# Weight loads and splits ahead of stores and residual loads in a two-layer encoder kernel

### Which function is being tuned?

```python
h = rms_norm(x, attn_norm_g)
q, k, v = split(h @ w_qkv, 3); q, k = rotary(q), rotary(k)     # 8 heads, 2 x 64 wide, V 128 wide
a = softmax(q1 @ k1.T) - lam * softmax(q2 @ k2.T)
x = x + (rms_norm(a @ v, subln_g) * 0.8) @ w_o
x = x + conv_ffn(rms_norm(x, ffn_norm_g[0]))
b, c, u = split(rms_norm(x, conv_norm_g) @ w_in, 3)
x = x + (b * dwconv3(c * u)) @ w_out
x = x + conv_ffn(rms_norm(x, ffn_norm_g[1]))
out = rms_norm(x, final_norm_g)
# conv_ffn(h): u = dwconv3(h @ w_up) + bias; (silu(gate) * val) @ w_down
```

### Which lines change?

In the QKV stage, the loads of the weight tiles of heads 0, 1 and 6 are put ahead of stores of the heads before, and ScalarE splits one tile each ahead of `q_hi` and `v_hi` of head 0 and ahead of `k_hi(0)`. In the conv output, five of the seven loads of the residual come behind the load of the third weight tile. In the first pair of each up stage, S4 runs ahead of S3, with the waits that go with it, and GpSimd makes `up_lo` of the first pair after the split of the last weight tile instead of before it.

```diff
-            for a in range(2):
-                qkv_head(a, a)
+            for n in (2, 3, 4, 5):
+                load_tile(sp, n, n % 2)
+            store_q(0)
+            load_tile(sp, 6, 0)
+            store_v(0)
+            store_k(0)
+            load_tile(sp, 7, 1)
+            store_q(1)
+            store_v(1)
             load_tile(sp, 8, 0)
+            store_k(1)
             sp.wait_ge(k_st, 32)
             load_k(0, 0)
             load_tile(sp, 9, 1)
...
-            qkv_head(HEADS - 2, 0)
-
-            for n in (T_WO - 1, T_WO, T_WO + 1):
+            for n in range(T_WO - 4, T_WO - 1):
+                load_tile(sp, n, n % 2)
+            store_q(HEADS - 2)
+            load_tile(sp, T_WO - 1, (T_WO - 1) % 2)
+            store_v(HEADS - 2)
+            store_k(HEADS - 2)
+
+            for n in (T_WO, T_WO + 1):
                 load_tile(sp, n, n % 2)
...
                         load_tile(sp, base + kt + 2, kt % 2, down_cols(base + kt + 2))
+                    if g == 2 and kt == 0:
+                        for t in range(3, KT):
+                            x_load(t)
...
                 sp.wait_ge(cyl, KT)
-                for kt in range(1, KT):
+                for kt in (1, 2):
                     x_load(kt)
...
-                    pe.wait_ge(f["out"], nth(g, "out", 3 * p + 3))
-                    up_product(g, p, O_S3, range(KP)).then_inc(f["mm"], 1)
-                    up_product(g, p, O_S4, range(KP)).then_inc(f["mm"], 1)
+                    pe.wait_ge(f["out"], nth(g, "out", 3 * p + (3 if p else 2)))
+                    for o in (O_S3, O_S4) if p else (O_S4, O_S3):
+                        if p == 0 and o == O_S3:
+                            pe.wait_ge(f["out"], nth(g, "out", 3))
+                        up_product(g, p, o, range(KP)).then_inc(f["mm"], 1)
...
-                        if j == 2:
+                        if j == 2 and h:
                             q_hi(h)
                             v_hi(h)
-                        split_hi(act, pair * 3 + (c + 2) // 2, c % 2)
+                        if h != 1 or j:
+                            split_hi(act, pair * 3 + (c + 2) // 2, c % 2)
...
+                    if h == 0:
+                        q_hi(h)
+                        v_hi(h)
+                        split_hi(act, 2, 1)
                     k_hi(h)
...
-                dve.wait_ge(F["mm"], nth(g, "mm", 7 * p + 5))
+                dve.wait_ge(F["mm"], nth(g, "mm", 7 * p + (5 if p else 6)))
...
                     if kt == KT - 3:
+                        up_lo(g, 0, 0)
                         first_lo(g)
...
-                    if kt == 4:
-                        up_lo(g, 0, 0)
```

### Where does the old version spend its time?

The page is one execution under the profiler, slowest core; times in us unless marked ns, Lnnn a source line. Parts: engine busy times, 40 slices in busy tenths (PEclk is TensorE's granted clock), DMA queues, the critical chain, the costliest instruction groups (busy, mean ns, idle before and its releaser), DMA issues.

```text
span 2379.3 us, 26048 instructions
## 1 busy us (share of the span) xinstructions
PE 2308.8 (97%) x10260; PEld 1875.0 (79%) x10260; DVE 1398.4 (59%) x1311; ACT 991.9 (42%) x1116; POOL 1142.5 (48%) x711
## 2 busy tenths in 40 slices
PE   8899989999999999999999999998999999999997
PEld 6688857777777888888888778887788888888886
DVE  7566799999466555556423654455665555563224
ACT  5111168888455444444312442234444444442112
POOL 1122213333477777765222787652877777732221
PEclk9999999999999999999999999999999999999999
DMA  3553374451322222223522322224222222234222
GB/s 131 167 174 127 133 203 108 105 131 33 130 98 80 80 83 91 85 80 109 192 92 91 110 80 71 71 100 166 83 95 80 80 80 82 94 125 168 92 80 94
DMA packets 79381, 254.23 MB, mean 107 GB/s; under 512 B 8608, under 2 KB 8992, under 8 KB 79264
## 3 DMA queue, kind: packets, MB, share of 16 engines
q1 hardware_dynamic: 79264, 252.63, 32.6%
HBM read 184.44 MB, written 68.16 MB: 106 GB/s over the span
## 4 chain that ended last, share of the span: by engine, by line
PE 73%; issue 14%; DVE 6%; ACT 3%; POOL 2%; DMA 1%; SPq 0%; POOLq 0%; DVEq 0%; ACTq 0%
PE PS L306 24%; PE PS L837 15%; PE PS L838 15%; PE PS L839 15%; DVE nb L1393 2%; POOL Wst L291 2%; PE PS L727 1%; PE PS L748 1%; PE PS L735 1%; PE PS L728 1%; DVE X L1412 1%; ACT X L1061 1%; DMA Wraw<-weights 1%; ACT At L1056 1%; PE PS L757 1%
## 5 line engine op out<-in xcount | busy, mean ns | idle before, releaser
L839 PE MATMUL PS<-XB,U 128*128 128x512 f32 x1556 | 605.4, 389 | 0.0
L837 PE MATMUL PS<-XB,U 128*128 128x512 f32 x1532 | 596.5, 389 | 3.5 <-DVE XB L1440 2.2
L838 PE MATMUL PS<-XB,U 128*128 128x512 f32 x1532 | 596.0, 389 | 0.0
L291 POOL TENSOR_TENSOR Wst<-Wraw,Wst 128x1024 fp32r<-128x1024 f32 (+1 forms) x87 | 206.1, 2371 | 676.9 <-ACT Wst L285 676.9
L306 PE MATMUL PS<-H,Wst 128*128 128x512 f32 x2070 | 470.5, 389 | 3.5 <-POOL Wst L291 3.1
L306 PEld LDWEIGHTS PS<-H,Wst 128*128 128x128 f32 x2070 | 388.2, 188 | 85.4 <-POOL Wst L291 3.4
L839 PEld LDWEIGHTS PS<-XB,U 128*128 128x128 f32 x1556 | 292.0, 188 | 60.4
L837 PEld LDWEIGHTS PS<-XB,U 128*128 128x128 f32 x1532 | 287.5, 188 | 65.7 <-DVE XB L1440 3.2
L838 PEld LDWEIGHTS PS<-XB,U 128*128 128x128 f32 x1532 | 287.5, 188 | 59.5
L1764 POOL TENSOR_TENSOR U<-U1f,U 128x2048 fp32r<-128x2048 f32 x56 | 259.0, 4625 | 8.6 <-POOL U2f L1738 0.9
L285 ACT ACTIVATE Wst<-Wraw 128x1024 fp32r<-128x1024 f32 (+1 forms) x87 | 88.4, 1019 | 386.4 <-DMA Wraw<-weights 386.3
(11 more groups left out here) (186 smaller groups left out, 3383.0 us busy)
## 6 DMA issues: line engine op xcount, KB each, us to landing
U1f<-ups SPq DMA_DIRECT2D x56, 512.0 KB, 4.5
U2f<-ups SPq DMA_DIRECT2D x56, 512.0 KB, 3.8
Wraw<-weights SPq DMA_DIRECT2D x55, 512.0 KB, 4.2
h_scratch<-Tv SPq DMA_DIRECT2D x47, 512.0 KB, 5.3
Hf<-h_scratch SPq DMA_DIRECT2D x44, 512.0 KB, 4.5
Wraw<-weights SPq DMA_DIRECT2D x32, 448.0 KB, 3.3
x_scratch<-X SPq DMA_DIRECT2D x24, 512.0 KB, 3.4
X<-x_scratch SPq DMA_DIRECT2D x24, 512.0 KB, 7.4
```

The costliest lines, as they stand in the source:

```text
L291: pool.tensor_tensor(w[:, 1, 0:cols], raw[:, 0:cols], w[:, 0, 0:cols].bitcast(F32), ALU.subtract).then_inc(w_lo, 1)
L837: pe.matmul(ps, wh, bh, start=begin, stop=False, skip_group_check=True)
L838: pe.matmul(ps, wh, bl, start=False, stop=False, skip_group_check=True)
L839: ins = pe.matmul(ps, wl, bh, start=False, stop=kp == KP - 1, skip_group_check=True)
```

### What were the times without the change?

| | before |
|---|---|
| median of three runs | 2382.67 us |
| the profiled execution, its own time | 2381.12 us |
| span of the profile | 2379.3 us |
| TensorE busy | 2308.8 us (97%) |
| VectorE busy | 1398.4 us (59%) |
| ScalarE busy | 991.9 us (42%) |
| GpSimd busy | 1142.5 us (48%) |
| granted TensorE clock, mean | 0.994 |

### Faster or slower?

Change in run time: -1.3%.

The kernel after takes 2352.69 us (median of four runs, 2351.13 to 2355.31) against 2383.15 us for the kernel before in four runs: 30.5 us less. The ratio is 0.9873, with a 95% interval of 0.9862 to 0.9885. The profiled execution took 2352.65 us, with a span of 2350.9 us and a mean granted clock of 0.997.

A forecast was written before the change was run, and what follows sets the result against it. TensorE, busy 97% of the span, was taken as the bound. QKV 15.5, conv output 6, S4 ahead of S3 2.5 and `up_lo` about 1 make 25 us: 2382.7 - 25 = 2357.7; predicted 2358 us, range 2350 to 2368.

The forecast's parts named there:

- The main cause: QKV: QKV stage: stops of 5.8 and 4.8 us go, plus 4 us and about 1 us more, 15.5 us in all.
- slow restart: QKV stage: 2 us of slow running put on each of the two stops, 4 us in the sum.
- third wait: QKV stage: a small further wait, put at about 1 us in the sum.
- The conv output: Conv output: the 7.81 us wait at the third tile nearly goes; net gain with the restart 6 us.
- 3 us that come back: Conv output, fourth tile: five residual loads and the store of X stand ahead, ScalarE waits; estimated loss 3 us.
- The moved `up_lo`: GpSimd's `up_lo` in the first pairs, moved: claimed to give about 1 us.
- S4 ahead of S3: First pairs: fills three waits for ScalarE's copy sP, about 0.8 us each, 2.5 us of the 3.6.
- The rival: DMA queue: late stores meet K and Q loads, tiles 8, 9 and fourth conv tile late; 2390 us; slower: 0.03.

### Why was the prediction right, and which step missed?

The forecast was 2358 us, 25 us less than before; measured were 2352.69 us, 30.5 us less. The direction and the main cause were right: TensorE's waits for weight tiles fell from 24.1 to 3.6 us, and about half of the gain is in the QKV stage. One term of the sum, taken back alone, measured far more than forecast; two were somewhat small.

**The main cause: QKV, right.** TensorE stopped twice in heads 0 and 1, for 5.83 and 4.78 us. The prediction put down the first to a tile that had landed but that ScalarE split only behind a result still in rotation on VectorE, the second to a load behind stores. It added a slow restart to each and 1 us for a third wait: 15.5 us in all. In the trace after, the V of head 6 is scaled 15.7 us earlier. With the QKV part alone the kernel took 2368.34 us, 14.9 us less than before, half of the whole gain. That this lies so near 15.5 is in part luck: that kernel's trace led by 16.9 us at the third W_o tile, with a gain in the last heads that was not forecast, and lost 2.1 us again at a new stop of 2.00 us in W_o. What the prediction didn't say is that the halves don't add. With the early split alone the time stayed (2385.4 us, ratio 1.0006) and the second stop grew to 13.89 us; with the early loads alone 7.8 us were gained.

**The last heads, left out.** The load of head 7's last tile ahead of two stores of head 6 also took away a stop, which stood in the trace before:

```profile
287.55 0.70 PE L306 MATMUL PS<-XGh,Wst 128*128 128x512 f32 x2 [1.38 <-POOL Wst L291]
```

It was in the total of the waits, but not in the sum; between heads 6 and 7 the lead grew by 1.6 us.

**The conv output, right in kind, a little small.** The prediction gave 6 us: a stop of 7.81 us that nearly goes, 2 us of restart, and 3 us that come back because ScalarE must wait for the store of X before it splits the fourth tile. The three figures give 6.8 us, so 0.8 us was left for what stays of the stop; the 3 us were an estimate that named no row. In the two profiled runs 5.2 us of stops and 2.3 us of slower matmuls went, 7.5 us. With the seven loads put back alone the kernel took 2361.0 us, 7 to 8 us more than after, of which the trace puts 6.6 us in the conv output. ScalarE did wait for that store, for 8.01 us, but the store ended early enough that TensorE stood for only 1.00 us at the fourth tile: that term was three times too large. At the third and fifth tiles 1.06 and 0.51 us stayed.

The third tile of the conv output shows the queue at work. Issued at 1617.90 us behind seven residual loads, it could be split at 1628.94 us; issued at 1597.70 us behind two, at 1601.96 us. That is 11.0 against 4.3 us. The Trainium skill, "DMA: Bandwidth & Descriptors", section "Queues, rings and completion order", says that each DMA engine takes a queue's descriptors in ring order; the two rows agree.

**The moved `up_lo`: the step that failed.** The prediction said: "The moved `up_lo` gives about 1 us." No row stood behind that figure. With that move alone taken back the kernel took 2359.28 us, about 6 us more, though the intervals leave the size loose. `up_lo` holds GpSimd for 4.9 us, and with it ahead of the last weight tile's split, TensorE stopped for 2.67 us in the first down stage and for 1.95 us in the conv output, and the clock fell behind the first of these (42 matmuls in 11.42 us). The first stop stood in the trace before, where the clock did not fall:

```profile
1360.21 9.81 PE L306 MATMUL PS<-H,Wst 128*128 128x512 f32 x42 [2.67 <-POOL Wst L291]
```

It is one of the eight waits in the 24.1 us; the prediction had located four of them. In W_o a stop of 2.0 us came in three of five traces with the old order. In the other two, the profiled run before among them, TensorE waited 1.91 and 1.95 us soon after instead for XB, an input of the up product that VectorE makes, so no row of the trace before showed that stop. The 1.95 us stop in the conv output came only with the seven loads moved: the four traces with the old order of both, where the third tile stops TensorE for 7.09 to 8.43 us, have none at the last tile. So the worth of this move depends on what else is in place and on the run. Between the two profiled runs the first pairs and the stages ahead of them gave 3.6 us (1.3, 1.5 and 0.8), for this move and S4 together, which is what was forecast for both (3.5 us). What the move gives on the kernel before alone was not run.

**S4 ahead of S3, right in the trace, open in the time.** Predicted were three waits of 0.8 us, put at 2.5 us (they add up to 2.4). Undone, three waits of 0.78 us come back in the trace; the time (2354.63 us) is within its uncertainty of the kernel after.

**The rival was far too large.** It had loads of K and Q for attention, behind the late stores, hold up weight tiles 8 and 9 (counted from 0) by some 10 us, and the fourth conv tile by 8 us; no row stood behind these sizes. In the trace after, neither of the two QKV tiles stops TensorE, and the fourth conv tile does for 1.00 us. The wait that it named does exist in small: tile 9's load goes out behind five loads of K, and the tile could be split 8.3 us later, against 3.7 us for the next one. In two of five traces with this QKV stage TensorE then stood for it, for 0.40 and 1.12 us.

### What carries over to other kernels?

Where one engine's queue holds both the feed of the bottleneck (loads and splits of weights) and the drain of its results (stores, result splits), put the feed first wherever its buffer is free, and do it on every queue of the chain at once: here one half alone gave 0 and the other half 7.8 us, of 15 for both with one more load in the last heads. When a trace lists eight waits, locate all eight before pricing the change; a small one may move or grow in other runs, and one that is taken away can uncover the next. A helper's instruction of some 5 us ahead of a tile that is needed within a job's length is worth checking on the engine's own timeline.

### What did the runs show of the hardware that was not expected?

TensorE's clock can fall behind a stop of about 2 us, and does not always. Stretches of 4 us in which TensorE restarts, 0.5 to 1.1 us after their start (columns: stretch, length, busy us of PE, PEld, DVE, ACT and POOL, granted clock, DMA share, GB/s), for the early split alone, the early loads alone, the residual loads put back, and the kernel after:

```profile
694.00:698.00 4.00, 2.86 (x7) 2.31 (x8) 2.81 (x2) 3.67 (x5) 1.25 (x2) 0.64 0.01 4
```

```profile
685.00:689.00 4.00, 3.24 (x14) 2.74 (x15) 3.20 (x2) 3.28 (x5) 1.26 (x2) 1.00 0.02 4
```

```profile
1358.00:1362.00 4.00, 3.46 (x9) 2.76 (x10) 2.54 (x2) 2.40 (x4) 3.86 (x2) 0.62 0.00 0
```

```profile
1357.00:1361.00 4.00, 3.32 (x15) 2.74 (x15) 2.53 (x2) 2.55 (x4) 3.72 (x2) 1.00 0.00 0
```

The stops ahead were 1.97, 1.98, 1.82 and 1.81 us. Behind two of them the mean granted clock of the stretch was 0.64 and 0.62, a mix of the two levels; behind the other two it stayed full, 14 and 15 matmuls against 7 and 9. It is much the same behind the stops of 2.65 to 2.68 us ahead of one job of the first down stage: its 42 matmuls took 9.8 us in two traces and 11.4 us in three. After the stops of 5.83, 4.78 and 7.81 us in the trace before the clock fell each time: to a mean of 0.62 between 64 and 70 us, 0.66 between 82 and 87 us, and 0.50 between 1632 and 1638 us. What decides it behind a short stop stays open. The Trainium skill, "TensorE: Matmul & The Clock Gate", Part 1, names the two levels, 1.2 GHz when idle and 2.4 GHz when busy; 0.50 and 1.00 are these two.
